# Attention of three tiles and the projection of the recurrence's inputs: two stages put into one

**Profile.** How to read it: one execution, slowest core, us unless ns; L and a number is a source line. 1 busy time by engine, 2 the same in 40 slices (tenths; PEclk the granted TensorE clock), 3 DMA queues, 4 the chain that set the end, 5 groups by cost and what they waited for, 6 DMA issues and landing times.

```text
span 4338.5 us, 36478 instructions
## 1 busy us (share of the span) xinstructions
PE 3403.1 (78%) x11284; PEld 1996.5 (46%) x11284; DVE 3099.6 (71%) x6059; ACT 790.4 (18%) x1362; POOL 1806.7 (42%) x1558
## 2 busy tenths in 40 slices
PE   5766859878878398783898666799899898999991
PEld 2434445455436254452555455444444444444440
DVE  2143140156778878887679899788888988888897
ACT  1141020124013211232121244110000011000100
POOL 0000000045555566622123412566666666666664
PEclk8877969989999699895999777899999999999995
DMA  6201113288898899955767766999999999999997
GB/s 278 73 23 64 40 44 125 95 314 305 324 319 278 278 376 380 370 166 186 231 230 266 254 179 179 344 411 412 398 412 411 398 412 411 400 412 404 405 408 275
DMA packets 456963, 1224.53 MB, mean 282 GB/s; under 512 B 41188, under 2 KB 185972, under 8 KB 454716
## 3 DMA queue, kind: packets, MB, share of 16 engines
q0 software_dynamic: 221184, 805.40, 49.1%
q1 hardware_dynamic: 129040, 205.62, 13.6%
q10 hardware_dynamic: 106560, 211.35, 12.9%
HBM read 1159.89 MB, written 62.33 MB: 282 GB/s over the span
## 4 chain that ended last, share of the span: by engine, by line
DVE 26%; PE 21%; DMA 20%; issue 10%; POOL 5%; ACT 2%; SPq 1%; ACTq 0%; DVEq 0%; POOLq 0%
DMA expert_rows<-in_expert_u,expert_index 11%; PE ps_all L1960 11%; DVE expert_rows L2803 9%; POOL expert_rows L2572 5%; DVE acc L2821 3%; PE ps_all L1983 2%; DVE keep L2233 2%; DMA expert_rows<-in_expert_v,expert_index 2%; DMA hT<-in_w_blk 2%; PE ps_all L1409 1%; PE ps_all L1147 1%; DMA x_rows<-side 1%; DMA score_rows<-side 1%; PE ps_all L1372 1%; PE ps_all L1375 1%
## 5 line engine op out<-in xcount | busy, mean ns | idle before, releaser
L2572 POOL DMA_INDIRECT expert_rows<-in_expert_u,expert_index x768 | 884.6, 1152 | 1107.1 <-DVE acc L2821 429.1
L2572 POOL DMA_INDIRECT expert_rows<-in_expert_v,expert_index x768 | 910.6, 1186 | 789.5 <-DVE dots L2803 472.9
L2821 DVE SCALAR_TENSOR_TENSOR acc<-expert_rows,weights,acc 128x1024 f32<-128x1024 f32 x756 | 942.1, 1288 | 112.1 <-DMA expert_rows<-in_expert_v,expert_index 109.4
L2803 DVE CUSTOM_DVE_ANT_0 expert_rows<-expert_rows,h_rows_sb 128x1024 f32<-128x1024 f32 x768 | 916.7, 1222 | 72.1 <-DMA expert_rows<-in_expert_u,expert_index 63.2
L2280 PE MATMUL ps_all<-branchT,side 128*128 128x512 f32 x1536 | 729.5, 627 | 136.6 <-DVE side L2245 134.5
L2271 PE MATMUL ps_all<-hT,side 128*128 128x384 f32 x2048 | 684.2, 488 | 18.3 <-ACT side L2215 17.2
L1960 PE MATMUL ps_all<-hT,side 128*128 128x384 f32 x1600 | 550.2, 501 | 57.2 <-ACT hT L2041 18.5
L2280 PEld LDWEIGHTS ps_all<-branchT,side 128*128 128x128 f32 x1536 | 303.7, 201 | 524.0 <-issue 338.8
L2271 PEld LDWEIGHTS ps_all<-hT,side 128*128 128x128 f32 x2048 | 390.4, 191 | 318.0 <-issue 80.2
L1960 PEld LDWEIGHTS ps_all<-hT,side 128*128 128x128 f32 x1600 | 311.0, 196 | 278.2 <-ACT hT L2041 19.1
L2260 PE MATMUL ps_all<-keep 128*128 128x128 f32 x768 | 149.3, 366 | 81.4 <-DVE keep L2233 54.8
(11 more groups left out here) (384 smaller groups left out, 3844.0 us busy)
## 6 DMA issues: line engine op xcount, KB each, us to landing
side<-in_expert_uT ACTq DMA_DIRECT2D x128, 512.0 KB, 7.1
branchT<-in_expert_vj ACTq DMA_DIRECT2D x128, 512.0 KB, 9.4
side<-in_w_blk SPq DMA_DIRECT2D x60, 512.0 KB, 5.8
w_mod_ring<-in_w_mod SPq DMA_DIRECT2D x12, 2048.0 KB, 17.1
gate_rows<-branchT ACTq DMA_DIRECT2D x12, 2048.0 KB, 10.4
keep<-gate_rows ACTq DMA_DIRECT2D x32, 768.0 KB, 12.1
side<-in_w_oT SPq DMA_DIRECT2D x24, 512.0 KB, 4.8
side<-in_w_pqT SPq DMA_DIRECT2D x24, 512.0 KB, 5.5
```

The source lines that it names most:

```text
L2572: pool.indirect_dma_start(rows[:, r % ROWS, :], None, io[table], bass.IndirectOffsetOnAxis(ap=eidx[:, q % 3, k:k + 1], axis=0)).then_inc(r ...
L2803: dve.tensor_tensor_reduce(rows[:, r % ROWS, :], rows[:, r % ROWS, :], h2[:, :], 1.0, 0.0, ALU.mult, ALU.add, dot[:, j, k:k + 1]).then_inc ...
L2821: dve.scalar_tensor_tensor(own, rows[:, r % ROWS, :], wgt[:, j, k:k + 1], own, ALU.mult, ALU.add).then_inc(row_used, 1)
```

**Old kernel.**

| | before |
|---|---|
| median of three runs | 4339.7 us |
| profiled execution, its own time | 4340.38 us |
| its span | 4338.5 us |
| TensorE busy | 3403.1 us (78%) |
| VectorE busy | 3099.6 us (71%) |
| ScalarE busy | 790.4 us (18%) |
| mean granted TensorE clock | 0.881 |

**Computes.**

```python
z = h @ w_in + b_in
aq, ak, av, af, bq, bk, bv, bi, bf, bo, ga, gb = jnp.split(z, ...)
...
def fox_attend(q, F_q, q_pos, k, v, F_k):          # branch A
    s = jnp.einsum('blhd,bshd->bhls', q, k).astype(jnp.float32) * (A_HEAD_DIM ** -0.5)
    s = s + F_q[..., None] - F_k[:, :, None, :]
    mask = jnp.arange(k.shape[1])[None, :] <= q_pos[:, None]
    p = jax.nn.softmax(jnp.where(mask, s, NEG), axis=-1).astype(v.dtype)
    return jnp.einsum('bhls,bshd->blhd', p, v)
...
qb = bq.reshape(bsz, L, B_HEADS, B_QK_DIM)          # inputs of branch B
kb = bk.reshape(bsz, L, B_HEADS, B_QK_DIM) * (B_QK_DIM ** -0.5)
vb = bv.reshape(bsz, L, B_HEADS, B_V_DIM)
ha, hb, state = token_mix(qa, ka, va, lfa, qb, kb, vb, ib, lfb)
merged = jax.nn.sigmoid(ga) * (ha @ w_pa) + jax.nn.sigmoid(gb) * (hb @ w_pb)
```

**Patch.** The attention and projection B share one block. Projection B becomes a generator of 144 small pieces ("passes": one product of 384 or 512 columns, or four of 128), and TensorE takes three of them at two places in each of the 24 attention steps: before the transposes and before the product with the values. The order of the 16 pieces of output is 4 blocks, 4 row tiles, 4 blocks, 4 row tiles. VectorE takes each finished output in the step in which it is made. The loop over head pairs is unrolled, the score buffer shrinks from two banks to one per step, and the freed banks hold the projection. The fill of ones, a block of its own, moves ahead of the attention.

```diff
+MIXED = [(None, n) for n in range(4)] + [(0, n) for n in range(len(NOW))] + [(None, n) for n in range(4, 8)] + [(1, n) for n in range(len(NOW))]
+FILL = 3
+def mixed_ends():
+    ends, at = [], 0
+    for r, _ in MIXED:
+        at += KD + 2 if r is None else KD
+        ends.append((at - 1) // (2 * FILL))
+    return ends
...
+            last = {0: None, 1: None}                        # sync engine
+            for x, (r, n) in enumerate(MIXED):
+                if r is None:
+                    if last[n % 2] is not None:
+                        sp.wait_ge(made, last[n % 2] + 1)
+                    last[n % 2] = x
+                    sp.dma_start(w[:, n % 2, :, :], io["w_blk"][BLK_QB + n]).then_inc(w_loaded[n % 2], 16)
+                elif n == 0:
+                    if r:
+                        sp.wait_ge(made, MIXED.index((r - 1, len(NOW) - 1)) + 1)
+                    sp.dma_start(wr[:, :, :], io["w_row"][1 + r]).then_inc(wr_loaded, 16)
...
+            def project():                                   # TensorE
+                for x, (r, n) in enumerate(MIXED):
+                    if x >= 2:
+                        pe.wait_ge(taken, x - 1)
+                    if r is None:
+                        pe.wait_ge(w_loaded[n % 2], n // 2 * 16 + 16)
+                        for lo, hi, at in NOW_COLS:
+                            for k in range(KD):
+                                mm = pe.matmul(ps_m[:, x % 2, lo:hi], w[:, n % 2, k, :], hT[:, k, at:at + hi - lo],
+                                               start=(k == 0), stop=(k == KD - 1))
+                                if hi == TN and k == KD - 1:
+                                    mm.then_inc(made, 1)
+                                if lo == 0 or k % 4 == 3:
+                                    yield
+                    else:
+                        t = NOW[n]
+                        pe.wait_ge(wr_loaded, 16 * r + 16)
+                        for k in range(KD):
+                            mm = pe.matmul(ps_m[:, x % 2, :], hT[:, k, t * P:(t + 1) * P], wr[:, k, :], start=(k == 0), stop=(k == KD - 1))
+                            if k == KD - 1:
+                                mm.then_inc(made, 1)
+                            yield
+            work = project()
+            def fill():
+                for _ in range(FILL):
+                    next(work, None)
...
+            for b in range(BEATS):
+                p, hh, t = of(b)
+                if b % U == 0:
+                    scores(b)
+                if b % U + 1 < U:
+                    scores(b + 1)
+                fill()
+                pe.wait_ge(prob_ready, b + 1)
+                if b >= 2:
+                    pe.wait_ge(probT_ready, b - 1)
+                for k in range(t + 1):
+                    mm = pe.transpose(ps_t[:, b % 2, k * P:(k + 1) * P], prob[:, b % 2, k * P:(k + 1) * P], ident)
+                mm.then_inc(turned, 1)
+                fill()
+                if b >= 2:
+                    pe.wait_ge(out_taken, b - 1)
+                pe.wait_ge(probT_ready, b + 1)
+                for k in range(t + 1):
+                    mm = pe.matmul(ps_o[hh * AD:(hh + 1) * AD, b % 2, 0:P], vp[:, k, hh * AD:(hh + 1) * AD],
+                                   probT[:, b % 2, k * P:(k + 1) * P], start=(k == 0), stop=(k == t))
+                mm.then_inc(out_ready, 1)
...
+                dve.wait_ge(turned, b + 1)                   # VectorE
+                dve.tensor_copy(probT[:, b % 2, 0:(t + 1) * P], ps_t[:, b % 2, 0:(t + 1) * P]).then_inc(probT_ready, 1)
+                for x, end in enumerate(ends):
+                    if end == b:
+                        take(x)
+                dve.wait_ge(out_ready, b + 1)
...
-        phase_project(nc, io, "B", BLK_QB, hT, qkb, [(1, kb), (2, vb)])
```

More of the change, by code:

```diff
@@ L521, in _, with phase_attend_project @@
             dve.wait_ge(value_taken, NV)
-def phase_attend_prompt(nc, io, qk, va, negF, haT, ident, causal, head_rows, spilled):
+MIXED = [(None, n) for n in range(4)] + [(0, n) for n in range(len(NOW))] + [(None, n) for n in range(4, 8)] + [(1, n) for n in range(len(NOW))]
[6 more added lines that the diff above has]
+    return ends
+def phase_attend_project(nc, io, qk, va, negF, haT, ident, causal, head_rows, spilled, hT, qkb, value_rows, wr):
     NPT, SEQ = FIRST, TC
     U = 2 * NPT
-    BATCH = [(u % NPT) // 4 + 1 for u in range(U)]
-    BASE = [sum(BATCH[:u]) for u in range(U)]
-    NBATCH = sum(BATCH)
+    BEATS = 4 * U
     with ExitStack() as ctx:
@@ L539, in phase_attend_prompt @@
         prob = m.sb("prob", [P, 2, SEQ])
-        probT = m.sb("probT", [P, 2, 4 * P])
+        probT = m.sb("probT", [P, 2, NPT * P])
         nmax = m.sb("nmax", [P, 2])
@@ L543, in phase_attend_prompt @@
         rinv = m.sb("rinv", [P, 2])
-        ps_s = m.ps("ps_s", [P, 2, 1024])
+        w = m.sb("w_ringB", [P, 2, KD, P])
+        bb = m.sb("b_blocksB", [P, NBLK])
+        br = m.sb("b_rowsB", [P, 2, 512])
+        ps_s = m.ps("ps_s", [P, 2, 512])
         ps_t = m.ps("ps_t", [P, 2, 512])
         ps_o = m.ps("ps_o", [P, 2, 512])
+        ps_m = m.ps("ps_mixed", [P, 2, 512])
         spill_stored = m.sem("spill_stored")
+        b_loaded = m.sem("b_loadedB")
+        w_loaded = m.sems("w_loadedB", 2)
+        wr_loaded = m.sem("wr_loadedB")
+        made = m.sem("mixed_made")
+        taken = m.sem("mixed_taken")
+        blanked = m.sem("q_blanked")
         staged_qk = m.sem("staged_qk")
@@ L557, in phase_attend_prompt @@
         probT_ready = m.sem("probT_ready")
-        out_ready = m.credited("out_ready")
+        out_ready = m.sem("out_ready")
         out_taken = m.sem("out_taken")
         block = ctx.enter_context(nc.Block())
+        ends = mixed_ends()
+        of = lambda b: (b // U, b % U // NPT, b % NPT)
         @block.sync
         def _(sp):
+            last = {0: None, 1: None}
[9 more added lines that the diff above has]
+                    sp.dma_start(wr[:, :, :], io["w_row"][1 + r]).then_inc(wr_loaded, 16)
             for to, value in spilled:
@@ L569, in _ @@
         def _(pool):
-            with pool.Fori(0, 4) as p:
-                pool.wait_ge(out_ready, p * U + 1)
-                pool.tensor_copy(sel[:, :, :], head_rows[:, bass.ds(p * 2, 2), :]).then_inc(staged_sel, 1)
+            for p in range(4):
+                if p:
+                    pool.wait_ge(out_ready, p * U)
+                pool.tensor_copy(sel[:, :, :], head_rows[:, 2 * p:2 * p + 2, :]).then_inc(staged_sel, 1)
         @block.scalar
         def _(act):
[L576 to L588, removed]
@@ new lines, in _ @@
+            act.dma_start(bb[:, :], io["b_blk"]).then_inc(b_loaded, 16)
+            for r in range(2):
+                act.dma_start(br[:, r, :], io["b_row"][1 + r:2 + r, :].to_broadcast([P, 512])).then_inc(b_loaded, 16)
+            for b in range(BEATS):
+                p, hh, t = of(b)
+                if b % U == 0:
+                    if p:
+                        act.wait_ge(out_ready, p * U)
+                    act.activation(vp[:, :, :], va[:, 0:NPT, p * P:(p + 1) * P], ACT.Copy).then_inc(staged_v, 1)
+                n = (t + 1) * P
+                act.wait_ge(nmax_ready, b + 1)
+                if b >= 2:
+                    act.wait_ge(turned, b - 1)
+                act.activation(prob[:, b % 2, 0:n], ps_s[:, b % 2, 0:n], ACT.Exp, bias=nmax[:, b % 2:b % 2 + 1],
+                               accum_out=rsum[:, b % 2:b % 2 + 1]).then_inc(exp_done, 1)
+                act.wait_ge(rinv_ready, b + 1)
+                act.activation(prob[:, b % 2, 0:n], prob[:, b % 2, 0:n], ACT.Copy,
+                               scale=rinv[:, b % 2:b % 2 + 1]).then_inc(prob_ready, 1)
@@ L590, in _ @@
         @block.tensor
         def _(pe):
[L592 to L633, removed]
@@ new lines, in _, with scores @@
+            work = project()
+            def fill():
+                for _ in range(FILL):
+                    next(work, None)
+            def scores(b):
+                p, hh, t = of(b)
+                n = (t + 1) * P
+                if b % U == 0:
+                    pe.wait_ge(staged_qk, 3 * p + 3)
+                    pe.wait_ge(staged_sel, p + 1)
+                    pe.wait_ge(staged_v, p + 1)
+                if b == 0:
+                    pe.wait_ge(blanked, 2)
+                if b >= 2:
+                    pe.wait_ge(exp_done, b - 1)
+                pe.matmul(ps_s[:, b % 2, 0:n], qp[:, hh, t * P:n], kp[:, 0:n], start=True, stop=False)
+                pe.matmul(ps_s[:, b % 2, 0:n], sel[:, hh, :], negF[:, 0:n], start=False, stop=False)
+                pe.matmul(ps_s[:, b % 2, t * P:n], ident, causal, start=False, stop=True).then_inc(scores_ready, 1)
@@ L637, in _ @@
             for hh in range(2):
[L638 to L667, removed]
@@ L668, in _, with take @@
-            dve.wait_ge(out_taken, 4 * U)
```

(53 more changed lines are left out.)

**Predicted.** The prediction took the attention as bound by a chain between engines and projection B by TensorE alone. Savings of 23.5, 14.2, 3 and 8 us made 48.7, less some 4, about 45 us: 4295 us, 8 in 10 between 4282 and 4309.

**After the run.** The kernel now needs 1.1% less time.

After the change the median of four runs is 4289.07 us (4283.45 to 4306.48), against 4339.17 us for the kernel before (4334.77 to 4348.0). The ratio is 0.9885, with a 95% interval of 0.9862 to 0.9907: about 50 us less.

A forecast was written before the change was run, and what follows sets the result against it.

The forecast's parts named there:

- Filled waits: In the attention steps, waits for copied transposes (16.8 us) and scaled probabilities (6.7 us) are filled, saving 23.5 us.
- A fill of about 2.4 us outlasts each wait: Each of two fills per attention step, near 2.4 us, is longer than any single wait it stands before.
- Waits for weights: In projection B, waits of 6.3 and 7.9 us go because weights load behind other work, saving 14.2 us.
- A faster clock: Attention products at a clock nearer 1.00 save 8 us; projection B's second four row tiles, 30.80 to about 27.7, save 3.
- 4 us off for what stays: Some 4 us deducted: staging at each pair's start is not filled, and a few VectorE takes delay the chain.
- The total: For the whole kernel, terms of 48.7 us less some 4 us leave a gain of about 45 us.
- The way to a slower kernel: TensorE's mixed stream granted 0.50: attention and projection grow to some 290 us, kernel about 4405 us; chance of slower 0.03.
- That the stages follow one another: Attention and projection B both lie on the path, so what they save moves the kernel's end by as much.
- Early loads, unrolling and one stage boundary less, without mixing: Rival set for the experiments: these make the gain, so without mixing the stretch stays at 195 to 200 us; no chance given.
- The clock alone: Rival set for the experiments: the gain is clock alone, so moving all passes to one place loses at most 3 us.

The follow-up runs named there:

- the three variants: The changed kernel with all passes behind the attention (4330.18 us), all six ahead of the transposes (4306.09 us), or all six ahead of the product with the values (4297.37 us).

**Why the prediction was right.**

The main cause is what was forecast: TensorE was idle in the steps of the softmax chain, and the projection's passes, which need nothing from that chain, fill the idle time. In the attention TensorE waited 16.8 us for copied transposes and 6.7 us for scaled probabilities; in the joint block it waits for neither (0.0 us). With the same block, the same early loads and all passes run behind the attention, 17.6 and 5.8 us of waits came back, and the stretch from the first score to the recurrence's first product took 230.1 us instead of 194.7 us. So the mixing is worth 35.4 of the 56.7 us by which this stretch became shorter (251.4 us before); waits for weights, now loaded during the attention, are the largest part of the rest.

- **Filled waits, forecast 23.5 us.** Right, in sum and in parts. With all six passes of a step ahead of the transposes, the wait for the copied transposes came back alone (14.4 us); with all six ahead of the product with the values, the wait for the probabilities came back alone (7.5 us).
- **A fill of about 2.4 us outlasts each wait.** Right. Three passes took 2.1 to 2.8 us, and the longest of the two waits had been 1.3 us. In one step of the trace the copied transposes are ready at 342.08 us and TensorE comes for them at 344.13 us.
- **Waits for weights, forecast 14.2 us.** Right in the block: 6.2 us ahead of the blocks and 7.9 us between the row tiles are gone. Part of the first was the small block that sets the ones; it now runs earlier, and the idle time ahead of the first projection grew from 23.5 us to 24.8 to 25.1 us in the four kernels that have it there, so about 1.4 us were only moved.
- **A faster clock, forecast 8 us in the attention and 3 us in the row tiles.** Right in kind, too small as a term: TensorE's busy time over both stages fell by 17.3 us, from 180.2 to 162.85 us. With the passes behind the attention it had fallen by 6.0 us, to 174.2 us (3 us of them in the projection, as forecast); the mixing gave another 11.4 us. One reason is the clock taken for the attention: 0.87 was that of one pair, while the whole attention stood at 0.83, with 0.79 in its second and fourth pair. An estimate from that, 64.33 x (1 - 0.83 / 0.99), is 10.4 us instead of 8. The other reason is not the clock: with all passes ahead of the values the clock was 0.99 too, and yet TensorE was busy 2.0 us longer, with waits in 11 steps, 0.18 us for each. At that rate the 24 and 8 waits of the attention before come to some 6 us of busy time, again an estimate, and the forecast had no such term. How the 17.3 us divide between the two was not measured.
- **4 us off for what stays.** Not needed. The staging at a pair's start does stay, 1.55 us at each of the last three, but the sum had never counted that wait as saved, so its staying costs nothing; it even became shorter (2.08 us before; 18.8 instead of 20.5 us in all). The takes of finished outputs, feared as a delay, cost nothing that the trace shows: with them in the steps TensorE has no wait there.
- **The total, forecast 45 us, measured 50.1 us.** So near partly by luck. In the stretch itself the gain was 56.7 us, 12 us more than forecast: 6.3 us in TensorE's busy time, the 4 us taken off without need, and 1.7 us of staging. Some 7 us of that did not reach the end of the kernel, as told in the last point.
- **The way to a slower kernel: a clock of 0.50 for the mixed stream.** It did not come: the joint block was granted 0.99, with TensorE busy for 162.85 of its 167.50 us. Its price was also set too low: the forecast had both stages grow to 290 us and the kernel to 4405 us, but 162.85 us of work at 0.99 would be some 320 us at 0.50, an estimate that lets busy time grow as the clock falls.
- **That the stages follow one another, so that the gain moves the end.** Right but for some microseconds. The stretch is 56.7 us shorter and the median 50.1 us. About 1.4 us went with the moved block of ones, and the recurrence took 125.5 to 127.1 us in the four kernels with the joint block against 125.0 us in the one before. The rest lies in code that wasn't changed: the first projection began anywhere from 132.3 to 140.1 us after the start (130.8 us before), and the expert stage took 3694 us in the profiled execution of the changed kernel but 3682 to 3684 us in the profiles of the kernel before and of the three variants. Part of that is the spread of single executions. But the medians of the three variants also gained less than their stretches, by 5 to 13 us, so some of it may come with the change; one profile each can't say, and the cause stays open.

The rivals fell. Early loads, unrolling and one stage boundary less, without mixing, are worth 21.3 us of the stretch, not 56.7 us. The clock alone is not it either: with TensorE equally loaded in every step and clocks of 0.97 and 0.99, putting all passes in one place lost 19.3 and 9.5 us of the stretch, of which 14.4 and 7.5 us are waits that returned.

The Trainium skill says in "Perfetto Trace Analysis", section "Optimization Strategy", that a kernel whose most-contended engine changes over time may gain from interleaving its regimes. This case is near to that and not the same: TensorE was the busiest engine in both stages (64.33 us in the attention, 115.9 us in the projection), but in the first it waited on a chain. Interleaving gained here too: a latency-bound stage of 94.3 us and a stage of 123.8 us in which TensorE worked nearly all the time became one of 167.5 us.

**What to carry to other kernels.**

Where a chain passes between engines and one of them has independent work in a neighbouring stage, cut that work into pieces and place some ahead of every wait, each share longer than the wait it stands before (here 2.1 to 2.8 us against at most 1.3 us; smaller shares were not tried); one large share per step leaves the other wait open (9.5 and 19.3 us here). Read the wait at each place from the trace first: the sum of those waits was the surest term of the forecast. The clock's term wants the granted clock of the whole stage, not of its best part. Take nothing off for a wait that the sum had not counted as saved.

**What was not expected of the hardware.**

The same gap is not followed by the same clock. The second pair begins after a wait of 1.55 us both in the changed kernel and in the one with the passes behind the attention. In the changed kernel the first products of 128 columns then took 0.49 and 0.39 us for two records, at full clock (the brackets give TensorE's idle time before the instruction and what ended it):

```profile
329.82 0.49 PE L672 MATMUL ps_s<-k_pair,q_pair 128*128 128x128 f32 x2 [1.55 <-DVE k_pair L728]
330.15 0.39 PE L673 MATMUL ps_s<-keep,sel_pair 128*128 128x128 f32 x2
```

With the passes behind the attention they took 0.80 and 0.63 us, the 1.2 GHz level:

```profile
303.20 0.84 PE L693 MATMUL ps_o<-probT,v_pair 128*64 128x128 f32 x6 [0.74 <-DVE probT L736]
305.59 0.80 PE L671 MATMUL ps_s<-k_pair,q_pair 128*128 128x128 f32 x2 [1.55 <-DVE k_pair L729]
306.18 0.63 PE L672 MATMUL ps_s<-keep,sel_pair 128*128 128x128 f32 x2
```

TensorE's work before the gap differs: there the gap of 1.55 us came after waits of 0.85, 1.23 and 0.74 us within the last steps, here after uninterrupted work. But the waits just ahead of a gap do not settle it. With all six passes of a step ahead of the transposes, each gap of 1.55 us at the start of the second, third and fourth pair came after waits of 0.5, 0.6 and 0.7 us in the last three steps. The next products ran at full clock in the second pair (0.49 us) and slower in the third and fourth (0.72 and 0.76 us):

```profile
326.11 0.49 PE L672 MATMUL ps_s<-k_pair,q_pair 128*128 128x128 f32 x2 [1.55 <-DVE k_pair L728]
...
374.69 0.72 PE L672 MATMUL ps_s<-k_pair,q_pair 128*128 128x128 f32 x2 [1.55 <-DVE k_pair L728]
```

Over a whole stage the granted clock was higher where TensorE waited less: 0.83 and 0.86 for the attention alone, 0.97 with a wait left in all 24 steps, 0.99 with waits left in 11 steps or in none. So short waits can cost slower products on top of their own length; what decides it at a single gap is not shown. The Trainium skill says in "TensorE: Matmul & The Clock Gate", section "What's actually happening", that "the default state is throttled, and activity releases the throttle"; this trace agrees, with 0.83 for the attention alone and 0.99 for the joint block.
